# Ten gate-up pairs with three Strassen blocks each instead of two, in a one-core hybrid decoder layer

## The diff under test

`UP_PLAN` orders the blocks of ten of the eleven gate-up pairs (the first has a plan of its own, unchanged). Three Strassen blocks (1, 3, 5) stand in place of two (3, 5), with plain blocks between them, and one plain block behind the last in place of two. A pair has 22 steps instead of 20. The activations' sums are made for three blocks instead of two, in buffers of their own. In `fold_rest` the second half of the fold, two steps behind the last sum, moves to the step before the last, where the first join also is: in these pairs all of the fold stands in one step, ahead of the first join.

```diff
-UP_PLAN = "O0 O1 W3 O2 O4 W5 O6 O7".split()
+UP_PLAN = "O0 O2 W1 O4 W3 O6 W5 O7".split()
...
-        both = at("x2_both", S + 4 * K1, [2, CK, SEQ])
-        x_sum = at("x2_sums", S, [2, 4, P])
-        xs_hi = at("x2_sums_hi", S + 12 * K1, [2, 4, P], F32R)
+        both = at("acts_both", S + 4 * K1, [2, CK, SEQ])
+        x_sum = at("acts_sums", S, [2, 4, P])
+        xs_hi = at("rnn_sums_hi", S + 12 * K1, [2, 4, P], F32R)
+        us_hi = at("x2_sums_hi", S + 8 * K1, [3, 4, P], F32R)
+        us = at("x2_sums", U + 24 * K1, [3, 4, P])
+        x2_both = at("x2_both", S, [3, CK, SEQ])
...
-                    for c, kind, kp in pair_of(first, xhi, xlo, xs_hi, xs_lo, X_SUMS):
+                    for c, kind, kp in pair_of(first, xhi, xlo, us_hi, (us_lo[0][:, 0], us_lo[0][:, 1], us_lo[1][:, 0]), X_SUMS):
...
-                if at_ is not None and c == at_ + 2:
+                if at_ is not None and c == min(at_ + 2, len(STEPS[first]) - 2):
                     V_.tensor_tensor(fold[:, 1, 1, :], Q5, fold[:, 0, 1, :], ALU.subtract)
                     then(V_.tensor_tensor(fold[:, 1, 0, :], Q5, fold[:, 1, 0, :], ALU.subtract))
                     dve.sem_inc(sem("folded"), 1)
...
-                                picked = [x[:, :, :].rearrange("p (j b) t -> p j b t", b=NB)[:, 1:3, 2:4, :].bitcast(F32) for x in (xhi, xlo)]
-                                then(V_.tensor_tensor(both[:, :, :, :], picked[0], picked[1], ALU.add))
-                                sums_of(x_sum, both)
+                                picked = [x[:, :, :].rearrange("p (j b) t -> p j b t", b=NB)[:, 0:3, 2:4, :].bitcast(F32) for x in (xhi, xlo)]
+                                then(V_.tensor_tensor(x2_both[:, :, :, :], picked[0], picked[1], ALU.add))
+                                sums_of(us, x2_both)
                             if c == 2:
-                                sums_lo(xs_lo[:, :, :, :], x_sum[:, :, :, :], xs_hi[:, :, :, :])
+                                dve.wait_ge(sem("sums_hi"), made[2] + 1)
+                                V_.tensor_tensor(us_lo[1][:, 0], us[:, 2], us_hi[:, 2].bitcast(F32), ALU.subtract)
+                                sums_lo(us_lo[0][:, :, :, :], us[:, 0:2], us_hi[:, 0:2])
```

More of the change, by code:

```diff
@@ L226, in build @@
         ks_hi = at("x_sums_hi", STAGE[0], [2, 4, P], F32R)
-        xs_lo = at("x2_sums_lo", STAGE[1], [2, 4, P], F32R)
+        us_lo = [at("x2_sums_lo0", STAGE[1], [2, 4, P], F32R), at("x2_sums_lo1", S + 14 * K1, [1, 4, P], F32R)]
+        xs_lo = at("acts_sums_lo", STAGE[1], [2, 4, P], F32R)
         stage = [at(f"stage{n}", STAGE[n], [TT, GW]) for n in range(2)]
@@ L519, in pair_of @@
                     if kind == "B":
-                        last = products(gps[p1][:, 0, :], sh[:, w, 3, :], sl[:, w, 3, :], s, 1, False, False)
+                        last = products(gps[p1][:, 0, :], sh[:, w, 3, :], sl[w][:, 3, :], s, 1, False, False)
                     if kind == "C":
-                        products(Q5, sh[:, w, 0, :], sl[:, w, 0, :], s, 0, begin, end)
+                        products(Q5, sh[:, w, 0, :], sl[w][:, 0, :], s, 0, begin, end)
                         last = products(gps[p0][:, 1, :], xh[:, k1, tok1], xl[:, k1, tok1], s, 1, False, False)
                     if kind == "D":
-                        products(P7, sh[:, w, 2, :], sl[:, w, 2, :], s, 0, begin, end)
-                        last = products(P6, sh[:, w, 1, :], sl[:, w, 1, :], s, 1, begin, end)
+                        products(P7, sh[:, w, 2, :], sl[w][:, 2, :], s, 0, begin, end)
+                        last = products(P6, sh[:, w, 1, :], sl[w][:, 1, :], s, 1, begin, end)
                     last.then_inc(w_used[s], 1)
@@ L596, in _ @@
                 first = ("rnn_out", q)
-                for c, kind, kp in pair_of(first, vhi, vlo, xs_hi, xs_lo, R_SUMS):
+                for c, kind, kp in pair_of(first, vhi, vlo, xs_hi, (xs_lo[:, 0], xs_lo[:, 1]), R_SUMS):
                     if q == 0 and c == 0:
@@ L612, in _ @@
                     first = ("k", j)
-                    for c, kind, kp in pair_of(first, xhi, xlo, ks_hi, xs_lo, K_SUMS):
+                    for c, kind, kp in pair_of(first, xhi, xlo, ks_hi, (xs_lo[:, 0], xs_lo[:, 1]), K_SUMS):
                         if kind == "A" and kp == FIRST_SUM[first]:
@@ L769, in _ @@
                 for q in range(0, KG if part == "a" else KG // 2, 2):
-                    for c, kind, kp in pair_of(("down_" + part, q), inner_hi, inner_lo, fs_hi, fs_lo, F_SUMS[part]):
+                    for c, kind, kp in pair_of(("down_" + part, q), inner_hi, inner_lo, fs_hi, [fs_lo[:, w] for w in range(4)], F_SUMS[part]):
                         if c == 3 and q == 0:
@@ L1153, in _ @@
                             if c == 1:
-                                sums_hi(xs_hi[:, :, :, :], x_sum[:, :, :, :])
+                                sums_hi(us_hi[:, :, :, :], us[:, :, :, :])
                         if j > 0:
```

## The computation

```python
SEQ, D_MODEL, D_FF = 256, 2048, 5632

def swiglu(h, w_gate, w_up, w_down):
    return (jax.nn.silu(h @ w_gate) * (h @ w_up)) @ w_down

def reference(...):
    ...
    h = rmsnorm(x, norm_ffn_g[l])
    x = x + swiglu(h, w_ffn_gate[l], w_ffn_up[l], w_ffn_down[l])
    return rmsnorm(x, norm_final_g)
```

## Where the time went without the edit

| what | value |
|---|---|
| time, median of 3 | 1754.9 us |
| the profiled execution's own time | 1755.17 us |
| its span | 1753.0 us |
| TensorE (PE) busy | 1739.0 us, 99% |
| VectorE (DVE) busy | 1270.6 us, 72% |
| ScalarE (ACT) busy | 969.1 us, 55% |
| share of PE in the chain that ended last | 97% |
| low part of a chunk, `w_lo` from `w_raw`, 128x1024 on DVE | 1187 ns each |
| high part of a chunk, `w_hi` from `w_raw`, 128x1024 on ACT | 1030 ns each |
| granted TensorE clock | 0.999 |

### Its profile

How to read it: one execution, slowest core, us unless ns; L and a number is a source line. 1 busy time by engine, 2 the same in 40 slices (tenths; PEclk the granted TensorE clock), 3 DMA queues, 4 the chain that set the end, 5 groups by cost and what they waited for, 6 DMA issues and landing times.

```text
span 1753.0 us, 20282 instructions
## 1 busy us (share of the span) xinstructions
PE 1739.0 (99%) x7932; PEld 1444.7 (82%) x7932; DVE 1270.6 (72%) x1383; ACT 969.1 (55%) x1204; POOL 28.4 (2%) x54
## 2 busy tenths in 40 slices
PE   8999999999999999999999999999999999999998
PEld 6888888888888888888888888888888888888886
DVE  7577677887575757555565578888888788888774
ACT  6767678554555555544455465555554545555553
POOL 1000000000000000000000000000000000000000
PEclk9999999999999999999999999999999999999999
DMA  8565665666565655556756455566666565666574
GB/s 283 173 200 167 204 193 163 198 208 201 164 208 167 216 168 191 171 188 207 250 185 189 140 173 183 191 196 197 195 203 210 183 207 192 192 192 195 193 241 140
DMA packets 176047, 338.22 MB, mean 193 GB/s; under 512 B 10704, under 2 KB 15312, under 8 KB 175696
## 3 DMA queue, kind: packets, MB, share of 16 engines
q1 hardware_dynamic: 173232, 327.72, 59.4%
q0 software_dynamic: 1296, 5.24, 0.9%
q10 hardware_dynamic: 1424, 3.97, 0.6%
HBM read 334.80 MB, written 2.10 MB: 192 GB/s over the span
## 4 chain that ended last, share of the span: by engine, by line
PE 97%; DVE 1%; DMA 1%; issue 0%; ACT 0%; ACTq 0%; POOLq 0%; POOL 0%; DVEq 0%
PE group L470 28%; PE group L472 28%; PE group L471 28%; PE side L470 2%; PE side L533 2%; PE side L472 2%; PE side L471 2%; DMA x_T_in<-in_x_T 0%; DMA w_raw<-in_w_ffn_down 0%; PE side L651 0%; PE side L635 0%; PE group L797 0%; PE group L796 0%; DVE w_lo L1208 0%; PE group L798 0%
## 5 line engine op out<-in xcount | busy, mean ns | idle before, releaser
L1208 DVE TENSOR_TENSOR w_lo<-w_raw,w_hi 128x1024 fp32r<-128x1024 f32 x612 | 714.1, 1187 | 301.2 <-ACT w_hi L831 295.4
L831 ACT ACTIVATE w_hi<-w_raw 128x1024 fp32r<-128x1024 f32 x612 | 624.2, 1030 | 554.8 <-PE group L472 448.6
L470 PE MATMUL group<-w_hi,x_hi 128*128 128x512 f32 x1466 | 575.4, 392 | 2.0 <-DVE w_lo L1283 1.8
L472 PE MATMUL group<-w_hi,x_lo 128*128 128x512 f32 x1466 | 570.8, 389 | 0.0
L471 PE MATMUL group<-w_lo,x_hi 128*128 128x512 f32 x1466 | 570.7, 389 | 0.0
L470 PEld LDWEIGHTS group<-w_hi,x_hi 128*128 128x128 f32 x1466 | 275.3, 188 | 60.5 <-issue 2.2
L472 PEld LDWEIGHTS group<-w_hi,x_lo 128*128 128x128 f32 x1466 | 275.2, 188 | 57.6
L471 PEld LDWEIGHTS group<-w_lo,x_hi 128*128 128x128 f32 x1466 | 275.4, 188 | 55.4
L831 ACT ACTIVATE w_hi<-w_sums 128x1024 fp32r<-128x1024 f32 x80 | 84.8, 1061 | 140.3 <-PE group L472 102.5
L1208 DVE TENSOR_TENSOR w_lo<-w_sums,w_hi 128x1024 fp32r<-128x1024 f32 x80 | 97.7, 1223 | 50.7 <-ACT w_hi L831 50.5
L470 PE MATMUL group<-w_hi,v_hi 128*128 128x512 f32 x296 | 115.9, 391 | 0.0
(11 more groups left out here) (315 smaller groups left out, 1741.5 us busy)
## 6 DMA issues: line engine op xcount, KB each, us to landing
w_raw<-in_w_in SPq DMA_DIRECT2D x223, 512.0 KB, 4.2
w_raw<-in_w_ffn_gate SPq DMA_DIRECT2D x88, 512.0 KB, 4.0
w_raw<-in_w_ffn_up SPq DMA_DIRECT2D x88, 512.0 KB, 4.6
w_raw<-in_w_ffn_down SPq DMA_DIRECT2D x88, 512.0 KB, 4.7
w_raw<-in_w_rnn_proj SPq DMA_DIRECT2D x32, 512.0 KB, 4.6
w_raw<-in_w_attn_proj SPq DMA_DIRECT2D x32, 512.0 KB, 4.3
w_raw<-in_w_mix_out SPq DMA_DIRECT2D x32, 512.0 KB, 3.8
w_raw<-in_w_xkv SPq DMA_DIRECT2D x16, 512.0 KB, 3.8
```

The lines of the kernel that those rows point to most:

```text
L470: nc.tensor.matmul(out, h, whi[:, s, k, :], start=start, stop=False)
L472: return nc.tensor.matmul(out, l, whi[:, s, k, :], start=False, stop=stop)
L831: nc.scalar.activation(whi[:, s, ks], src[:, ks], ACT.Copy).then_inc(hi_ready[s], 1)
L1208: V_.tensor_tensor(wlo[:, s, ks], src[:, ks], whi[:, s, ks].bitcast(F32), ALU.subtract).then_inc(w_ready[s], 1)
```

## Timing with the edit

Slower: a run takes 0.59% more time than it did.

The changed kernel takes 1765.99 us (median of 5, 1765.07 to 1767.41) against 1754.9 us: a ratio of 1.0059, interval 1.0049 to 1.007 (the two medians alone give 1.0063), or 11.1 us slower. Its profiled execution has a span of 1764.2 us, 11.2 us more than before.

A forecast was written before the change was run, and what follows sets the result against it. TensorE, busy 40.00 of 40 us in the gate-up stage, was taken as the bound. 1754.9 + 5.2 (join wait less saving) + 3.5 (late low part) = 1763.6 us; predicted 1763.5 us, range 1757.0 to 1770.0.

The forecast's parts named there:

- the two places of the loss: End of each of ten pairs, net +5.2 us, and the second sum block at chunk 10 in six pairs, +3.5 us.
- The saving: TensorE in ten gate-up pairs: one more sum block, 21 matmuls for 24, takes 0.68 us off each, 6.8 us in all.
- The wait for the first join: End of each of ten pairs: fold and join end at 6.6 us, TensorE at 5.44 us, so it waits about 1.2 us.
- The durations of VectorE's steps: End of a pair: four fold steps of 0.68 us, 2.8 us with gaps, and a join of 1.22 us.
- The low part of the second sum block: Chunk 10, six pairs with inner sums: ready at 1273.7, TensorE there near 1272.9; 0.8 us late, up to +4.8, counted +3.5 us.
- the first wait: TensorE's wait of about 1.2 us for the first join at a pair's end, said to shift phases for chunk 10.
- The sum: Whole kernel: 1754.9 + 5.2 + 3.5 = 1763.6 us, the 5.2 being 10 x (1.2 - 0.68).

## Review

### Why the prediction was right

The measured 1766.0 us lies in the forecast range of 1757 to 1770 us, 2.5 us above the forecast 1763.5 us, and the direction and the two places of the loss were named. The main cause is the place of the last sum block. With one plain block behind it, all four steps of the fold and the gate join stand in VectorE's queue while TensorE has only that one block to do; TensorE may not open the next pair before the join, and waits 1.05 us by the record, 1.33 us by its matmul starts, in each of ten pairs: 13.3 us, more than the change itself cost. The kernel before, with nothing done but to put its last sum block (of two, as it had) one block later, and with it the last half of the fold a step earlier, took 1769.0 us, 13.6 us more, and showed these same ten waits; the changed kernel with the join ahead of half of the fold had none of them and took 1758.0 us, 8 us less.

- **The saving: three matmuls of 0.227 us per pair, 6.8 us over ten pairs.** Right, and it is there: in the first of the ten pairs, once its join is in time, the period is the whole 0.68 us shorter (42.38 us for 43.06 us). With both waits taken away by order alone, three sum blocks per pair took 1752.1 us, 3.3 us below the kernel before, so about half of the 6.8 us was kept. The low parts and joins of the other pairs come just in time, and delays, all but one without a recorded wait, took on average 0.4 us of each of the six pairs with inner sums and up to 0.4 us of the others.
- **The wait for the first join, 1.2 us in each of ten pairs.** The mechanism was right. The forecast laid the fold's start 2.5 us behind the last sum product, four steps of 2.8 us and a join of 1.22 us after it, against TensorE's last plain block of 5.44 us; measured were 2.5, 2.88 and 1.22 us. Its own terms add up to 6.5 us, not to the 6.6 us it went by, and leave 1.1 us. The size was 1.33 us, since the forecast counted only up to the join's end: the join starts at 1255.16 us, and TensorE's next matmul at 1256.43 us, where 1255.22 us (1254.99 + 0.227) was due. That is 1.21 us. The matmul behind it comes 0.34 us later instead of 0.227 us, another 0.11 us, which nothing in the forecast stood for. Ten times, 13.3 us for 12 us. Part of the 2.5 us is VectorE's own queue: ScalarE's copy that the fold starts from ends at 1251.59 us, and the fold begins at 1252.28 us, behind four low parts in a row. What a fold ahead of one of them would bring was not tried.
- **The durations of VectorE's steps.** Taken from the trace before, and the same after: 0.68 or 0.69 us for 512 elements, 1.22 us for 1024. The Trainium skill, "VectorE: DVE Perf Modes", the section on the TRN2 errata, gives (N + 151) / 0.96 ns for an fp32 addition of two tensors: 691 ns for 512, and worked out from it as an estimate 1224 ns for 1024. By that rule, the trace agrees.
- **The low part of the second sum block, up to 0.8 us late in six pairs.** Right in place and count: six waits of 0.40 to 0.44 us on that low part. The forecast took about three quarters of 4.8 us, 3.5 us, on the ground that the first wait would shift the phases. That size came out and its reason did not. TensorE's first matmul of the block starts 0.60 us late (1279.36 us, where 1278.53 + 0.227 = 1278.76 us was due), six times 3.6 us. But VectorE did not get ahead of TensorE by the first wait: its inner sums end 19.0 us behind the pair's first matmul, 18.9 us in the kernel before. The delay is under 0.8 us because TensorE itself came 0.4 us later than the forecast had it, 22.3 us instead of 21.9 us behind the start of the pair: 0.1 us went behind the join, some 0.1 us behind the transposes, and 0.2 us two chunks ahead, at the first plain block behind the first sum block (distances 0.30 and 0.34 us for twice 0.227 us; before, the same place had 0.29 and 0.33 us). That the discount fitted is luck. The second matmul again comes 0.11 us later, so the six cost 4.2 us in all.
- **The sum.** 13.3 + 4.2 - 6.8 = 10.7 us, which is what the periods of the ten pairs give; the times differ by 11.1 us, and the rest lies outside these pairs. The forecast had 12 + 3.5 - 6.8 = 8.7 us. The 2 us between are the slower start behind all sixteen waits (0.11 us each, 1.8 us in all) and 0.1 us each from the ten joins and the six low parts.

What did not decide: VectorE's load as such. It is busy for 41.65 us of a period of 44.68 us in the changed kernel, and for 41.41 us of 42.99 us once two orders are changed; the period fell by 1.69 us with the same work. (These are single periods.) With only two sum blocks per pair it was busy for 37.55 us of 44.64 us and TensorE waited all the same. Yet in the six pairs with inner sums the load is the next limit. With the inner sums alone moved behind the second sum block, the kernel fell only to 1763.7 us (2.3 us by the span, where 4.3 us were expected): the six waits vanished, and the wait for the join behind them grew from 1.05 to about 1.44 us. How much of this is the sum of the work and how much the order that is left was not separated.

The reason why the order counts so much stands in the trace as well: VectorE ran the steps of the fold, the join and the low parts strictly in the order of the code. The Trainium skill, "PSUM — Partial Sum Buffer", the section on engine and sequencer instructions, says the same of the queues of ScalarE, VectorE and GpSimd; the trace agrees, the gate join starting at 1255.16 us, behind the last fold step (1254.33 us, 0.68 us long), while the plain products it adds had been done for over two microseconds.

### What to carry to other kernels

When a change lightens the busiest engine, look at what that engine needs from the next one at the end of each unit of work, and lay out both queues in microseconds from the last product: here 5.44 us of matmuls stood against 2.5 + 2.9 + 1.22 us of ScalarE's and VectorE's work. Put the step that frees a buffer ahead of what only prepares data, as far as data allow; half of the fold was not needed for the join, and putting it behind gained 8 us (the up join moved ahead with it). On an engine that is 94% busy or more a step moved out of one deadline runs into the next, so count the slack at every deadline of the period before the gain is booked.

### What the runs showed of the hardware

A wait of TensorE costs more than the record of it. Recorded waits of 1.05 us put the next starts 1.33 us behind (0.28 us more), and waits of 0.44 us put them 0.71 us behind (0.27 us more), where a steady stream has 0.227 us from start to start: the first matmul is shown as 0.50 us long instead of 0.39 us, and the second starts 0.33 to 0.34 us after it instead of 0.227 us. When a low part or a join comes only just in time there is no recorded wait at all and still up to nearly 0.3 us lost: with both orders changed, the matmul at 1250.91 us starts 0.39 us behind its predecessor and the next one 0.34 us behind it. So distances of starts, and not the list of waits, should be summed: in the gate-up pairs 13.0 us of recorded waits stand for 17.5 us.
